# A two-layer hybrid backbone on eight cores: channel transforms gathered in one block, norm steps and owed sums moved

## The chip, the cores and the metric

The kernel runs on the 8 cores of one Trainium2 chip. Each core takes 4 of the 32 context sequences (1024 tokens) and one of the 8 latent sequences (1024 tokens), with all weights; nothing is exchanged between cores. The metric is the device time in microseconds of the slowest core.

## The reference, cut to what matters

Two layers over two groups of tokens, context (h = 0) and latent (h = 1). The even layer's mixer is a Fourier part beside an attention part, the odd layer's a short gated convolution; a ConvFFN follows each. Every part ends in an adaLN-gated residual and a layer norm.

```python
# layer 0
out = concat([fourier_mix(f), attn], axis=-1) @ w_out     # f, q, k, v = split(h @ w_in)
# layer 1
bg, cg, xin = split(h @ w_in, 3)
out = (bg * conv3_centred(cg * xin, conv_w)) @ w_out
# after each mixer and each FFN
x = layer_norm(ALPHA * x + gate * out, g, b)
# FFN
a, g = split(conv3_centred(h @ w_up, conv_w), 2)
out = (silu(g) * a) @ w_down
```

`fourier_mix` is a 2-D transform over the tokens and over 64 channels of a group. The kernel makes the token transform first (`dft_sample`), then the channel transform (`dft_channels`), of which one half of the output is a mirrored copy.

## The kernel before

Activations lie transposed: 128 channels on the partitions, 1024 tokens along the free dimension, 8 channel blocks for each half h. Each engine has its own program written out by hand, and `wait_ge` on named events ties them; an engine runs its own program strictly in that order. There is no scheduler. PSUM has 8 banks; two make a pair. `claim` on TensorE waits until the bank's earlier content has been read.

The stages in order: the opening and 16 QKV tiles (0 to 7 context, 8 to 15 latent), which carry the Fourier part along; the context attention of 16 units; the latent attention of 96 units, between which the context half's output projection, its norm statistics and its norm are placed by the unit's number; then FFNs, projections and mixers for the two halves by turns, and at the end the projection of the latent half's last FFN in blocks of 512, 256 and 256 tokens.

**F1_AT** says at which QKV tile TensorE makes which latent tile of the Fourier input (`f_tile(1, n, 7)`), the first of a tuple ahead of that tile's token transform, the others behind the transposes. **FILL_AT** puts the latent half's eight channel transforms (4 blocks, each plain and mirrored, all through bank 6), the transposes of tiles 6 and 7 and the last modulation slices between the units of the context attention.

**Norm generators.** A layer norm of 8 blocks is a generator (`post_norm`) that every engine advances one `step` at a time inside the following stage. On VectorE its steps are: negated mean and variance; their product; then for each block d the scaling by the inverse root, and the shift together with the output of the block before (which needs ScalarE's `h` of that block). On ScalarE: the square of the mean; the two functions of the inverse root; two empty steps; then for each block one step with `h`, which waits for VectorE's shift `n` of the same block, and one empty step.

**A mixer's channel block c** (`mixer_conv`): TensorE makes three parts (16 matmuls each); ScalarE copies part 1 (`xb`); VectorE multiplies it with part 0 (`u`); ScalarE scales (`cmid`); VectorE adds two taps and multiplies with part 2 (`cact`). Part p of block c takes pair (3c + p) mod 4, so part 1 of block c + 1 goes where part 0 of block c lay and waits for `u` of block c.

**Owed sums.** After a projection's last output block TensorE owes two matmuls for the mean and two for the squares (`mean_owed`, `squares_owed`); it makes them once the next output block is done, and VectorE's total sums (`zab`, `sab`) must be ready.

Of the kernel before, what the change touches and what calls it, by code (L numbers as in the profile page):

```python
# [100 lines left out]
F1_AT = {4: (0, 1), 5: (2, 3), 6: (4, 5), 7: (6, 7)}  # L101
# [60 lines left out]
FILL_AT = {0: ("tr", 6), 2: ("ch", 0, 0), 3: ("ch", 0, 1), 5: ("ch", 1, 0), 6: ("ch", 1, 1), 8: ("ch", 2, 0),  # L162
           9: ("ch", 2, 1), 11: ("ch", 3, 0), 12: ("ch", 3, 1), 14: ("tr", 7), 15: ("mod",)}
# [49 lines left out]
def emit(known):  # L213
# [119 lines left out]
    def tr_bank(h, i):  # L333
        return 6 if h == 1 and i >= 6 else 4 + i % 2

    def prompt_bank(jb):
        return (4, 5, 7)[jb % 3]

# [54 lines left out]
    def tensor_program(pe):  # L393
# [52 lines left out]
        def transposes(h, i):  # L446
            b = tr_bank(h, i)
# [71 lines left out]
        def qkv_pass():  # L519

            for g in range(16):
                h, i = divmod(g, 8)
                qkv_tile(h, i, ADA_AT.get(g))
                for n in F1_AT.get(g, ())[0:1]:
                    f_tile(1, n, 7)
# [7 lines left out]
                for n in F1_AT.get(g, ())[1:]:  # L533
                    f_tile(1, n, 7)
# [38 lines left out]
        def project(l, h, which, nK, late):  # L573

            nonlocal owed
            for b, (t0, n) in enumerate(blocks_of(l, h, which)):
# [4 lines left out]
                for d in range(8):  # L581
# [36 lines left out]
                    mean_owed()  # L618
                    squares_owed()
# [53 lines left out]
        def values_prompt(u):  # L673
# [3 lines left out]
            for n, kt in enumerate(ktiles):  # L677
                pe.wait_ge("v", 0, kt)
                pe.wait_ge("vones", 0)
                for a in range(2):  # L680
                    for t in range(2):
                        keys = pT[u % 4][:, a * 512 + n * nq + t * 128:a * 512 + n * nq + (t + 1) * 128]
                        ins = mm(bank(prompt_bank(u))[:, 65 * (2 * a + t):65 * (2 * a + t) + 65], keys,
# [21 lines left out]
        def turn_back(h, jb):  # L705
# [3 lines left out]
            ot = bank(prompt_bank(jb) if h == 0 else value_bank(jb)).bitcast(BF16)  # L709
# [4 lines left out]
        def fill(kind, *which):  # L714
            if kind == "tr":
                transposes(1, *which)
            elif kind == "ch":
                dft_channels(1, *which, 6)
            else:
                claim([6], ("modlast",))  # L720
                for s in (14, 15):
                    ada_mms(0, s, bank(6)[:, 6 * s - 84:6 * s - 78], s == 14)

        def attention_prompt():
            scores(0, 0, 0)
            scores(0, 1, 1)
            for u in range(16):
                claim([prompt_bank(u)], ("attn", 0, u))
# [5 lines left out]
                if u in FILL_AT:  # L734
                    fill(*FILL_AT[u])
# [31 lines left out]
        def attention_sample():  # L767
# [3 lines left out]
            for u in range(UNITS):  # L771
# [22 lines left out]
                if u in (OUT_END + 5, OUT_END + 8):  # L794
                    stats_half(0 if u == OUT_END + 5 else 1)
# [57 lines left out]
    def scalar_program(act):  # L853
# [68 lines left out]
        def qkv_pass():  # L922
            for g in range(16):
# [5 lines left out]
                if h == 0:  # L929
                    for n in F1_AT.get(g, ())[0:1]:  # L930
                        f_copy(1, n, 7)
# [5 lines left out]
                    for n in F1_AT.get(g, ())[1:]:  # L937
# [7 lines left out]
        def attention_prompt():  # L945

            for u in range(17):
                if u < 16:
                    exponential(0, u)
# [1035 lines left out]
```

## Time and profile before

| | us |
|---|---|
| median of 3 timed runs | 1670.93 |
| lowest, highest of them | 1527.47, 1789.79 |
| the profiled execution | 1525.2 |
| its span, slowest core | 1523.6 |
| spans of the 8 cores | 1518.8 to 1523.6 |
| TensorE busy | 1425.9 (94%) |
| VectorE, ScalarE, GpSimd busy | 1057.3, 655.4, 487.2 |
| mean granted TensorE clock | 0.978 of full |

The profiled execution took 1.6 us more than its span. The three timed runs lie far apart, and the profiled execution agrees with the lowest of them. Busy time of TensorE is not work at its peak; where it is without gaps, its own order and the granted clock set the time. PE is TensorE, DVE is VectorE, ACT is ScalarE and POOL is GpSimd.

### The profile page before, as it was taken

The numbers are of one execution on the slowest core, as the hardware profiler recorded it, in microseconds if no ns is written. First come the engines' busy times: TensorE is split into PE (matmuls) and PEld (weight loads), VectorE is DVE, ScalarE is ACT, GpSimd is POOL, SyncE is SP. The second block draws the span as 40 slices with busy tenths as digits, with TensorE's granted clock in tenths as the row PEclk, the third lists the DMA queues.
The fourth block names the chain that finished last, engine by engine and source line by source line (L and its number), as shares of the span: only waits on it lengthen the run. The fifth ranks groups of instructions, "written<-read, shape, count | busy, mean of one in ns | idle before, by whom it ended". The sixth has DMA issues, their size and how long they took to land.

```text
span 1523.6 us, 22245 instructions; the slowest of 8 cores (1518.8 to 1523.6 us)
## 1 busy us (share of the span) xinstructions
PE 1425.9 (94%) x8322; PEld 683.5 (45%) x8322; DVE 1057.3 (69%) x1127; ACT 655.4 (43%) x730; POOL 487.2 (32%) x385
## 2 busy tenths in 40 slices
PE   1789789889999999999999999999999999999996
PEld 0345444444444444444444444444444444444465
DVE  0267744588777697999524977977998525999557
ACT  0344578774444333555312423424555313444324
POOL 1135403203444432444331004005344332354322
PEclk9999889889999999999999999999999999999998
DMA  9967637976444533444544335334444533579202
GB/s 192 241 141 114 100 57 127 145 147 125 83 71 83 100 66 56 82 71 77 103 78 73 71 63 98 62 57 77 75 79 79 96 66 65 109 136 187 45 29 83
DMA packets 39769, 145.03 MB, mean 95 GB/s; under 512 B 5360, under 2 KB 9968, under 8 KB 39408
## 3 DMA queue, kind: packets, MB, share of 16 engines
q0 software_dynamic: 29584, 122.57, 47.2%
q1 hardware_dynamic: 10080, 21.05, 4.6%
q8 instruction: 68, 1.11, 0.3%
q14 instruction: 37, 0.30, 0.1%
HBM read 252.52 MB, written 9.44 MB: 172 GB/s over the span
## 4 chain that ended last, share of the span: by engine, by line
PE 85%; DVE 6%; DMA 4%; ACT 3%; issue 2%; POOL 0%; DVEq 0%; ACTq 0%; POOLq 0%
PE psall L404 84%; DMA slot<-w_ada 3%; DVE convr L1120 2%; DVE x L1120 1%; ACT convr L862 1%; DMA slot<-w_qkv 1%; ACT x L862 1%; DVE convr L1243 0%; DVE h L1126 0%; DVE x L1123 0%; DVE h L1129 0%; PE psall L711 0%; ACT rstd L862 0%; DVE x L1129 0%; ACT actr L862 0%
## 5 line engine op out<-in xcount | busy, mean ns | idle before, releaser
L404 PE MATMUL psall<-h,slot 128*128 128x512 bf16 x3840 | 843.5, 380 | 0.4 <-issue 0.4
L404 PEld LDWEIGHTS psall<-h,slot 128*128 128x128 bf16 x3840 | 372.0, 98 | 441.7 <-issue 3.8
L1123 DVE SCALAR_TENSOR_TENSOR convr<-psall,vec,convr 128x1023 f32<-128x1023 f32 (+1 forms) x352 | 447.2, 1280 | 70.0 <-ACT convr L862 51.1
L862 ACT ACTIVATE convr<-psall,vec 128x1024 f32<-128x1024 f32 x176 | 196.0, 1114 | 295.4 <-POOL actr L1675 152.3
L404 PE MATMUL psall<-actr,slot 128*128 128x512 bf16 (+1 forms) x1378 | 294.5, 376 | 2.4 <-DVE x L1123 2.4
L1123 DVE SCALAR_TENSOR_TENSOR x<-psall,dv,x 128x1024 f32<-128x1024 f32 (+2 forms) x88 | 86.9, 991 | 207.9 <-PE psall L404 207.8
L1675 POOL TENSOR_TENSOR actr<-convr 128x1024 bf16<-128x1024 f32 x88 | 208.4, 2368 | 26.5 <-ACT convr L862 23.0
L404 PEld LDWEIGHTS psall<-actr,slot 128*128 128x128 bf16 x1378 | 134.7, 98 | 160.8 <-issue 3.4
L862 ACT ACTIVATE convr<-x 128x1024 f32<-128x1024 f32 (+2 forms) x72 | 62.2, 866 | 265.2 <-DVE x L1123 256.7
L1657 POOL DMA_DIRECT2D slot<-w_up x88 | 51.3, 583 | 384.2 <-PE psall L404 373.9
L1120 DVE TENSOR_TENSOR x<-x,rstd 128x1024 f32<-128x1024 f32 (+2 forms) x160 | 168.0, 1068 | 3.0 <-ACT rstd L862 0.5
L1733 POOL TENSOR_TENSOR convr<-convr 128x1024 f32<-128x1024 f32 (+2 forms) x60 | 125.1, 2085 | 115.3 <-ACT convr L862 101.9
L862 ACT ACTIVATE x<-psall,negb 128x1024 bf16<-128x1024 f32 x112 | 120.7, 1116 | 21.7 <-PE psall L404 21.3
L862 ACT ACTIVATE convr<-convr 128x1024 f32<-128x1024 f32 (+1 forms) x120 | 99.3, 827 | 16.9 <-DVE convr L1123 15.2
L404 PE MATMUL psall<-slot,h 128*128 128x512 bf16 (+1 forms) x384 | 80.3, 366 | 15.3 <-DMA slot<-w_f 7.2
L404 PE MATMUL psall<-x 128*128 128x65 bf16 (+1 forms) x960 | 77.1, 248 | 9.4 <-ACT x L862 8.9
L862 ACT ACTIVATE convr<-psall 128x640 f32<-128x640 f32 (+2 forms) x56 | 39.2, 731 | 93.0 <-PE psall L404 77.4
L1120 DVE TENSOR_TENSOR convr<-convr,x 128x1024 f32<-128x1024 f32 (+5 forms) x60 | 62.9, 1048 | 6.6 <-DVE x L1123 2.0
L404 PEld LDWEIGHTS psall<-x 128*128 128x128 bf16 (+1 forms) x960 | 40.6, 101 | 59.6 <-issue 58.0
L862 ACT ACTIVATE h<-x,dv 128x1024 bf16<-128x1024 f32 x40 | 49.3, 1232 | 38.7 <-DVE x L1120 38.7
L404 PEld LDWEIGHTS psall<-slot,h 128*128 128x128 bf16 x384 | 37.7, 101 | 50.9 <-issue 25.6
L404 PE MATMUL psall<-actr,x 128*128 128x256 bf16 (+2 forms) x458 | 56.1, 281 | 0.1
(84 smaller groups left out, 749.2 us busy)
## 6 DMA issues: line engine op xcount, KB each, us to landing
slot<-w_up POOLq DMA_DIRECT2D x88, 512.0 KB, 5.6
slot<-w_ada POOLq DMA_DIRECT2D x32, 768.0 KB, 10.6
slot<-w_down POOLq DMA_DIRECT2D x25, 704.0 KB, 7.2
slot<-w_conv POOLq DMA_DIRECT2D x16, 768.0 KB, 7.5
x<-xT SPq DMA_DIRECT2D x16, 512.0 KB, 13.8
slot<-w_out POOLq DMA_DIRECT2D x16, 512.0 KB, 5.6
yT<-x SPq DMA_DIRECT2D x8, 512.0 KB, 5.7
x<-w_down POOLq DMA_DIRECT2D x5, 704.0 KB, 14.4
```

What stands on the lines that cost most here:

```text
L404: return pe.e.matmul(*a, **k)
L862: return act.e.activation(out=out, in_=in_, func=func, scale=scale, bias=bias)
L1120: return dve.e.tensor_tensor(out=out, in0=in0, in1=in1, op=op)
L1123: return dve.e.scalar_tensor_tensor(out=out, in0=in0, scalar=scalar, in1=in1, op0=op0, op1=op1)
L1657: pool.e.dma_start(out=slots[SLOT_OF[name]][:, 0:n], in_=src).then_inc(*C.inc("slot%d_in" % SLOT_OF[name], "w", *name))
L1675: return pool.e.tensor_tensor(out=out, in0=in0, in1=in1, op=ALU.mult)
L1733: pool.e.tensor_tensor(out=sacc[:, 0:n], in0=zsq[0][:, 0:n] if d == 1 else sacc[:, 0:n], in1=zsq[d % 2][:, 0:n], op=ALU.add).then_inc(*C.i ...
```

## The change

It has five parts.

1. Latent Fourier tiles are spread differently over tiles 4 to 7: the first one comes after tile 4's transposes, and tile 7 has three.
2. The latent half's channel transforms go ahead of the context attention, over banks 0 to 3. ScalarE takes the mirrored copies of blocks 1 and 3 from VectorE. The transposes and the last modulation slices also go ahead of the units, and these now use four output banks instead of three.
3. In the latent attention VectorE's `normalise` of a finished job goes ahead of the other work of its unit; the second half of the first norm's statistics goes one unit later; its root and all eight `normalise_first` go three units later.
4. In the mixers ScalarE takes 4 norm steps a channel block instead of 3, and VectorE takes 3 after the product instead of 2 (one more stands ahead of the taps, as it did).
5. In the last projection's blocks of 256 tokens the owed sums come after output block 1 instead of 0.

The two tables, in the head of the file:

```diff
-F1_AT = {4: (0, 1), 5: (2, 3), 6: (4, 5), 7: (6, 7)}
+F1_AT = {4: ((), (0,)), 5: ((1,), (2,)), 6: ((3,), (4,)), 7: ((5,), (6, 7))}
...
-FILL_AT = {0: ("tr", 6), 2: ("ch", 0, 0), 3: ("ch", 0, 1), 5: ("ch", 1, 0), 6: ("ch", 1, 1), 8: ("ch", 2, 0),
-           9: ("ch", 2, 1), 11: ("ch", 3, 0), 12: ("ch", 3, 1), 14: ("tr", 7), 15: ("mod",)}
```

TensorE, project:

```diff
                     ins.then_inc(*C.inc("pe_done", "pr", l, h, which, b, d))
-                    mean_owed()
-                    squares_owed()
+                    if n > 256 or d > 0:
+                        mean_owed()
+                        squares_owed()
```

TensorE, prompt attention:

```diff
+        def tiles_end():
+
+            for c in range(4):
+                dft_channels(1, c, 0, 2 * (c % 2))
+                dft_channels(1, c, 1, 2 * (c % 2) + 1)
+                if c == 1:
+                    transposes(1, 6)
...
         def attention_prompt():
+            tiles_end()
             scores(0, 0, 0)
             scores(0, 1, 1)
+            last_slices()
+            transposes(1, 7)
             for u in range(16):
-                claim([prompt_bank(u)], ("attn", 0, u))
+                claim([4 + u % 4], ("attn", 0, u))
                 if u + 2 < 16:
                     scores(0, u + 2, u % 2)
                 values_prompt(u)
                 if u > 0:
                     turn_back(0, u - 1)
-                if u in FILL_AT:
-                    fill(*FILL_AT[u])
             turn_back(0, 15)
```

TensorE, sample attention:

```diff
-                if u in (OUT_END + 5, OUT_END + 8):
+                if u in (OUT_END + 5, OUT_END + 9):
                     stats_half(0 if u == OUT_END + 5 else 1)
```

ScalarE, prompt attention:

```diff
+            for c in range(4):
+                b = 2 * (c % 2)
+                act.wait_ge("bd", 1, c, 0)
+                activate(hh[1][:, c, 0:512], bank(b), AF.Copy).then_inc(*C.inc("act_done", "fo", 1, c, 0))
+                if c % 2 == 1:
+                    act.wait_ge("bd", 1, c, 1)
+                    activate(hh[1][:, c, 512:513], bank(b + 1)[:, 0:1], AF.Copy)
+                    activate(hh[1][:, c, 513:1024], bank(b + 1)[:, 511:0:-1], AF.Copy).then_inc(
+                        *C.inc("act_done", "fo", 1, c, 1))
+            exponential(0, 0)
+            act.wait_ge("ada", 0, 15)
+            activate(mod[:, 0, 84:96], bank(6)[:, 0:12], AF.Copy).then_inc(*C.inc("act_done", "modlast"))
+            for u in range(1, 16):
+                exponential(0, u)
```

ScalarE, sample attention:

```diff
-                if u == OUT_END + 10:
+                if u == OUT_END + 13:
                     root_first()
```

ScalarE, mixer_conv:

```diff
                 activate(y, u, AF.Identity, scale=vslice("convc", 8 + c, 1)).then_inc(*C.inc("act_done", "cmid", h, c))
-                for _ in range(3):
+                for _ in range(4):
                     step(norm)
```

VectorE, end of the tiles:

```diff
             heads(15)
+            move_transposed(1, 6)
+            for c in (0, 2):
+                dve.wait_ge("bd", 1, c, 1)
+                b = bank(2 * (c % 2) + 1)
+                cp(hh[1][:, c, 512:513], b[:, 0:1])
+                cp(hh[1][:, c, 513:1024], b[:, 511:0:-1]).then_inc(*C.inc("dve_done", "fo", 1, c, 1))
+            move_transposed(1, 7)
```

VectorE, sample attention:

```diff
+                if u % 12 == 11:
+                    normalise(1, u // 12)
                 for d in range(8):
...
-                if u in (OUT_END + 6, OUT_END + 9):
+                if u in (OUT_END + 6, OUT_END + 10):
                     variance_half(0 if u == OUT_END + 6 else 1)
-                at = u - OUT_END - 11
+                at = u - OUT_END - 14
                 if at >= 0 and at % 3 == 0 and at // 3 < 8:
                     normalise_first(at // 3)
-                if u % 12 == 11:
-                    normalise(1, u // 12)
```

VectorE, mixer_conv:

```diff
-                for _ in range(2 if c > 0 else 3):
+                for _ in range(3):
                     step(norm)
```

**The order on the engines, at three places.** In these rows convr is the working region of a mixer's channel blocks, x1 and h1 the latent half's residual and modulated input, rstd the norm's factors and actr the products. ScalarE in the first mixer, before, from the norm's root to channel block 3:

```order
L862 ACTIVATE rstd<-rstd 128x1024
L862 ACTIVATE convr<-psall 128x1024
L862 ACTIVATE convr<-convr,vec 128x1024
L862 ACTIVATE h1<-x1,dv 128x1024 x2
L862 ACTIVATE convr<-psall 128x1024
L862 ACTIVATE convr<-convr,vec 128x1024
L862 ACTIVATE h1<-x1,dv 128x1024
L862 ACTIVATE convr<-psall 128x1024
```

The same place now:

```order
L860 ACTIVATE rstd<-rstd 128x1024
L860 ACTIVATE h1<-x1,dv 128x1024
L860 ACTIVATE convr<-psall 128x1024
L860 ACTIVATE convr<-convr,vec 128x1024
L860 ACTIVATE h1<-x1,dv 128x1024 x2
L860 ACTIVATE convr<-psall 128x1024
L860 ACTIVATE convr<-convr,vec 128x1024
L860 ACTIVATE h1<-x1,dv 128x1024 x2
```

Each copy of a projection's output (`convr<-psall`) opens a channel block. The first output step `h1<-x1` now stands ahead of block 1's copy, and two of them instead of two and one by turns stand between later copies.

VectorE at the same place, before, from block 1's product u to block 2's:

```order
L1120 TENSOR_TENSOR convr<-psall,convr 128x1024
L1120 TENSOR_TENSOR x1<-x1,rstd 128x1024
L1123 SCALAR_TENSOR_TENSOR convr<-convr,vec 128x4x255 x2
L1120 TENSOR_TENSOR actr<-psall,convr 128x1024
L1120 TENSOR_TENSOR x1<-x1,rstd 128x1024
L1126 TENSOR_SCALAR x1<-x1,vec 128x1024
L1120 TENSOR_TENSOR x1<-x1,rstd 128x1024
L1120 TENSOR_TENSOR convr<-psall,convr 128x1024
```

And now:

```order
L1121 TENSOR_TENSOR convr<-psall,convr 128x1024
L1121 TENSOR_TENSOR x1<-x1,rstd 128x1024
L1124 SCALAR_TENSOR_TENSOR convr<-convr,vec 128x4x255 x2
L1121 TENSOR_TENSOR actr<-psall,convr 128x1024
L1121 TENSOR_TENSOR x1<-x1,rstd 128x1024
L1127 TENSOR_SCALAR x1<-x1,vec 128x1024
L1121 TENSOR_TENSOR x1<-x1,rstd 128x1024 x2
L1127 TENSOR_SCALAR x1<-x1,vec 128x1024
L1121 TENSOR_TENSOR convr<-psall,convr 128x1024
```

Between the closing product of block 1 (`actr<-psall,convr`) and block 2's opening product there were three norm operations, and now there are five: two more, one tensor_tensor and one tensor_scalar.

TensorE from the last QKV tile's transposes into the prompt attention, before:

```order
L404 MATMUL psall<-actr 128x256 x12
L404 MATMUL psall<-actr,x1 128x65 x8
L454 MATMUL psall<-cbfs,convr 128x128 x6
L404 MATMUL psall<-actr 128x256 x4
L404 MATMUL psall<-actr,x1 128x65 x8
L711 MATMUL psall<-cbfs,convr 128x128 x2
L404 MATMUL psall<-actr 128x256 x4
L404 MATMUL psall<-actr,x1 128x65 x8
L711 MATMUL psall<-cbfs,convr 128x128 x2
L404 MATMUL psall<-actr,cbfs 128x511 x2
L404 MATMUL psall<-actr,cbfs 128x1
```

And now:

```order
L396 MATMUL psall<-actr,cbfs 128x511 x2
L396 MATMUL psall<-actr,cbfs 128x1
L396 MATMUL psall<-actr,cbfs 128x511 x2
L396 MATMUL psall<-actr,cbfs 128x1
L396 MATMUL psall<-actr,cbfs 128x511 x2
L396 MATMUL psall<-actr,cbfs 128x1
L396 MATMUL psall<-actr,cbfs 128x511 x2
L396 MATMUL psall<-actr,cbfs 128x1
L446 MATMUL psall<-cbfs,convr 128x128 x6
L396 MATMUL psall<-actr,cbfs 128x511 x2
L396 MATMUL psall<-actr,cbfs 128x1
L396 MATMUL psall<-actr,cbfs 128x511 x2
```

The channel transforms (`actr,cbfs 128x511`) stood between the units of the attention, one at a time, and now stand together ahead of the first scores, with tile 6's transposes after the fourth.

## Rows read from the trace of the kernel before

**Rows 1.** The page: the span, and the chain that ended last by engine.

```profile
span 1523.6 us, 22245 instructions; the slowest of 8 cores (1518.8 to 1523.6 us)
...
PE 85%; DVE 6%; DMA 4%; ACT 3%; issue 2%; POOL 0%; DVEq 0%; ACTq 0%; POOLq 0%
```

**Rows 2.** Waits of TensorE, 335 to 1524 us: us in total, times, longest us.

```profile
PE psall L404 <- DVE convr L1120: 4.2, 3, 2.6
PE psall L404 <- DVE x L1123: 2.4, 2, 1.2
```

**Rows 3.** Timeline of TensorE, first mixer: start, us, operation, idle before.

```profile
828.03 77.86 PE L404 MATMUL psall<-h,slot 128*128 128x512 bf16 x360
```

**Rows 4.** Timeline of VectorE, first mixer, channel blocks 0, 3 and 4.

```profile
838.83 2.55 DVE L1120 TENSOR_TENSOR x<-x,rstd 128x1024 f32<-128x1024 f32 x2
...
862.22 1.23 DVE L1120 TENSOR_TENSOR convr<-psall,convr 128x1024 f32<-128x1024 f32 x1
...
864.79 2.67 DVE L1123 SCALAR_TENSOR_TENSOR convr<-convr,vec 128x1020 f32<-128x1020 f32 x2 [0.21 <-ACT convr L862]
867.63 1.23 DVE L1120 TENSOR_TENSOR actr<-psall,convr 128x1024 bf16<-128x1024 f32 x1 [0.17 <-DVE convr L1123]
868.77 1.22 DVE L1120 TENSOR_TENSOR x<-x,rstd 128x1024 f32<-128x1024 f32 x1
...
870.63 1.22 DVE L1120 TENSOR_TENSOR x<-x,rstd 128x1024 f32<-128x1024 f32 x1
872.58 1.22 DVE L1120 TENSOR_TENSOR convr<-psall,convr 128x1024 f32<-128x1024 f32 x1 [0.73 <-ACT convr L862]
```

**Rows 5.** Timeline of ScalarE, first mixer, channel blocks 1 and 3 to 4.

```profile
840.38 1.02 ACT L862 ACTIVATE convr<-psall 128x1024 f32<-128x1024 f32 x1 [3.15 <-PE psall L404]
...
870.08 1.24 ACT L862 ACTIVATE h<-x,dv 128x1024 bf16<-128x1024 f32 x1 [4.26 <-DVE x L1120]
871.46 1.02 ACT L862 ACTIVATE convr<-psall 128x1024 f32<-128x1024 f32 x1
```

**Rows 6.** Timeline of TensorE, the QKV tiles, prompt tile 4.

```profile
90.37 2.29 PE L404 MATMUL psall<-slot,h 128*128 128x512 bf16 x5 [3.17 <-DVE h L1126]
```

**Rows 7.** Timeline of VectorE around the prompt attention.

```profile
174.75 1.03 DVE L1120 TENSOR_TENSOR convr<-convr 128x512 bf16<-128x512 f32 x2 [1.85 <-ACT x L862]
...
198.29 0.74 DVE L1129 CAST h<-psall 128x1 bf16<-128x1 f32 x2
```

**Rows 8.** Timeline of ScalarE around the prompt attention.

```profile
195.36 3.12 ACT L862 ACTIVATE x<-psall,negb 128x1024 bf16<-128x1024 f32 x3
...
204.49 4.18 ACT L862 ACTIVATE x<-psall,negb 128x1024 bf16<-128x1024 f32 x4 [0.60 <-PE psall L404]
```

**Rows 9.** TensorE in a stretch of the prompt attention: us, busy (count), granted clock, DMA share, GB/s.

```profile
176.00:182.00 6.00, 5.45 (x46) 0.50 0.58 92
```

**Rows 10.** Timeline of TensorE, sample attention.

```profile
239.68 0.38 PE L711 MATMUL psall<-cbfs,convr 128*128 128x128 bf16 x4 [1.59 <-DVE convr L1120]
...
286.94 0.38 PE L711 MATMUL psall<-cbfs,convr 128*128 128x128 bf16 x4 [2.00 <-DVE convr L1120]
...
301.85 2.26 PE L404 MATMUL psall<-x 64*128 64x512 bf16 x20 [3.75 <-ACT x L862]
```

**Rows 11.** Timeline of VectorE, sample attention.

```profile
302.21 2.55 DVE L1120 TENSOR_TENSOR x<-x,rstd 128x1024 f32<-128x1024 f32 x2
```

**Rows 12.** Timeline of TensorE, the last projection's blocks.

```profile
1470.08 2.56 PE L404 MATMUL psall<-actr,h 128*128 128x256 bf16 x22
...
1492.07 0.60 PE L404 MATMUL psall<-convr,cbfs 128*128 128x256 bf16 x2 [2.61 <-DVE convr L1120]
1492.51 4.23 PE L404 MATMUL psall<-actr,h 128*128 128x256 bf16 x22
```

**Rows 13.** VectorE in the last projection: us, busy (count), granted clock, DMA share, GB/s.

```profile
1473.00:1495.00 22.00, 20.73 (x38) 0.95 0.26 96
```

**Rows 14.** Timeline of VectorE, the last projection's last block.

```profile
1511.26 0.48 DVE L1123 SCALAR_TENSOR_TENSOR x<-psall,dv,x 128x256 f32<-128x256 f32 x1 [1.39 <-PE psall L404]
```

More of the change, by code:

```diff
@@ L523, in qkv_pass @@
                 qkv_tile(h, i, ADA_AT.get(g))
-                for n in F1_AT.get(g, ())[0:1]:
+                for n in F1_AT.get(g, ((), ()))[0]:
                     f_tile(1, n, 7)
@@ L532, in qkv_pass @@
                     transposes((g - 2) // 8, (g - 2) % 8)
-                for n in F1_AT.get(g, ())[1:]:
+                for n in F1_AT.get(g, ((), ()))[1]:
                     f_tile(1, n, 7)
@@ L708, in turn_back @@
             nt = jobs_of(h)[jb][2] // 128
-            ot = bank(prompt_bank(jb) if h == 0 else value_bank(jb)).bitcast(BF16)
+            ot = bank(4 + jb % 4 if h == 0 else value_bank(jb)).bitcast(BF16)
             for t in range(nt):
@@ L712, in turn_back, with last_slices @@
             ins.then_inc(*C.inc("pe_done", "ot", h, jb))
[L714 to L722, printed above, removed]
+        def tiles_end():
[4 more added lines that the diff above has]
+                    transposes(1, 6)
+        def last_slices():
+            claim([6], ("modlast",))
+            for s in (14, 15):
+                ada_mms(0, s, bank(6)[:, 6 * s - 84:6 * s - 78], s == 14)
         def attention_prompt():
+            tiles_end()
             scores(0, 0, 0)
             scores(0, 1, 1)
+            last_slices()
+            transposes(1, 7)
             for u in range(16):
-                claim([prompt_bank(u)], ("attn", 0, u))
+                claim([4 + u % 4], ("attn", 0, u))
                 if u + 2 < 16:
@@ L929, in qkv_pass @@
                 if h == 0:
-                    for n in F1_AT.get(g, ())[0:1]:
+                    for n in F1_AT.get(g, ((), ()))[0]:
                         f_copy(1, n, 7)
@@ L936, in qkv_pass @@
                         *C.inc("act_done", "Gb", 0, i))
-                    for n in F1_AT.get(g, ())[1:]:
+                    for n in F1_AT.get(g, ((), ()))[1]:
                         f_copy(1, n, 7)
@@ L945, in attention_prompt @@
         def attention_prompt():
-            for u in range(17):
-                if u < 16:
-                    exponential(0, u)
-                kind, *which = FILL_AT.get(u - 1, (None,))
-                if kind == "ch" and which[1] == 0:
-                    c = which[0]
-                    act.wait_ge("bd", 1, c, 0)
-                    activate(hh[1][:, c, 0:512], bank(6), AF.Copy).then_inc(*C.inc("act_done", "fo", 1, c, 0))
-                if kind == "mod":
-                    act.wait_ge("ada", 0, 15)
-                    activate(mod[:, 0, 84:96], bank(6)[:, 0:12], AF.Copy).then_inc(*C.inc("act_done", "modlast"))
+            for c in range(4):
[12 more added lines that the diff above has]
+                exponential(0, u)
         def exponential(h, u):
```

22 lines of the change are left out of this document (5 added, 17 removed).

## The prediction

> **What bounds the kernel now.** I read the page first [rows 1]: the chain that ended last lies on TensorE for 85% of the span, so what counts is where TensorE stands still or runs at half clock. Its waits come next. Behind 335 us only 6.6 us of them are left, 2.4 on the mixers' first output blocks and 4.2 on VectorE's total sums [rows 2]. So the long middle, mixers included, has nothing to win for TensorE and 1190 us of gapless work to lose. The rest of its waits lie ahead of 335 us, in the QKV tiles [rows 6], the context attention [rows 7 to 9] and the latent attention [rows 10, 11], and in the last projection [rows 12 to 14].
>
> **Mixers' norm steps (part 4).** This is the term that decides. First TensorE's own pace: 360 matmuls in 77.86 us [rows 3] make 0.216 us each, 3.46 us for a part of 16 and 10.36 us for a channel block of three. Counted back from the row's end, part 1 of blocks 3, 4, 5 and 6 starts at 857.4, 867.8, 878.2 and 888.5 us. That part waits for `u` of the block before. VectorE starts `u` of blocks 3 and 4 at 862.22 and 872.58 [rows 4], 10.36 apart, so `u` of block 2 started at 851.9; an operation takes 1.2 and I allow 0.1 for the signal. TensorE has 857.4 - 851.9 - 1.3 = 4.2 us in hand.
>
> Now the new order. ScalarE's fourth step in a block is a step with `h`. In block 0 it puts the first `h` ahead of block 1's copy, and from block 1 on it puts a second `h` ahead of the next copy, which waits for the second shift of that block on VectorE. VectorE's product `cact` is then followed by shift and output (from 868.77 to 870.63: 1.86), scaling (until the shift can start: 1.33, from two such operations in 2.55 of which the second takes 1.22), and the shift for which `h` waits. So these steps stand in one ring, on two engines:
> - `u` to the taps 2.57 (862.22 to 864.79), taps to `cact` 2.84, `cact` to the first shift 1.14, shift and output 1.86, scaling 1.33 [rows 4]
> - shift to `h` 1.31 (868.77 to 870.08), `h` to the copy 1.38, copy to `u` 1.12 (871.46 to 872.58) [rows 4, 5]
>
> The sum is 13.55 us for a block for which TensorE takes 10.36. Before, the last `h` waited for the first shift behind `cact`, the ring had neither the 1.86 nor the 1.33, and the same sum gave 10.36: it just fitted. Three intervals have the long ring (`u` of 1 to 2, 2 to 3, 3 to 4); block 4 has only one `h` left. Ahead of them the first `h` waits for the first shift, which ends at 838.83 + 2.55 = 841.38, and the copy comes at 841.47 + 1.38 = 842.85 instead of 840.38 [rows 4, 5]: 2.47 late. `u` of blocks 2, 3 and 4 comes 5.7, 8.9 and 12.0 us late, and less the 4.2 in hand TensorE is behind by 1.5, 4.7 and 7.8 us. It waits three times, for 1.5, 3.2 and 3.1, and never gets it back, since it is the bound behind. The other claims (`cact` two blocks back, the copy one block back) come later than that only by less. The second mixer has the same operations at the same pace. Term: +15.6 us. What the denser steps give (a norm finished a block or so earlier) is worth nothing: no row of TensorE waits for it.
>
> **Latent Fourier tiles (part 1).** At tile 4 TensorE stands 3.17 us for VectorE's modulated input [rows 6]. Now the token transform and the transposes go first and fill part of the wait; tile 5 starts some 3.1 us earlier. But one tile less was made by then (8 matmuls, 1.7 at 0.216 each), and tile 7's three need one more copy out of the one bank, which I estimate at 0 to 0.9 of waiting. Gain 0.5 to 1.4; I take 0.8.
>
> **Channel transforms ahead (part 2).** What starts the context attention is VectorE, in both kernels: its last heads end at 174.75 + 1.03 = 175.8 [rows 7]. Until then TensorE's early scores gain nothing; now they are not made at all, because banks 1 and 3 wait for mirrored copies of which block 0's stands behind those heads. From 175.8 on: the transposes' copy and the mirrored copy, 0.74 each at most [rows 7]; three transforms of 1023 columns at the half clock that the stretch shows [rows 9], 0.85 each and signals; scores, 0.5. The first exponential comes at about 180.9. Sixteen at 1.04 (3.12 for three [rows 8]) with 0.2 of gaps where TensorE runs at half clock, and 1.5 to 2 for the modulation copy and slower first units, end near 200; the last output takes 2.4 more until the latent attention's first exponential, near 202. It was 204.49 [rows 8]. The copies that ScalarE takes cost it two times some 0.7, and they lie in its idle time. Gain 2.5, bounds 0 (TensorE at half clock for twice as long) and 4 (no half clock behind 180). If the cover fails and VectorE's two copies come one behind the other with the transforms between, that is the 0.
>
> **Latent attention (part 3).** Three waits of TensorE [rows 10]. The 1.59 at the third job goes: `normalise` no longer stands behind a residual and two sums, and ScalarE's exponentials, which bound this stage, get 1.7. The 2.00 at the sixth job only moves: the copy back now stands behind the total sums, two operations of 1.2, and TensorE waits for that one instead. The 3.75 behind the root goes, but the root comes later by three units and the statistics by one, so VectorE's eight norm blocks start at about 302.2 + 1.3 in the old time. They fill VectorE for 31 us (3.36 each, two jobs' normalisation between), and it ends at about 333.4, while TensorE's long stretch of [rows 2] began at 335 before. So VectorE is late next, and of 3.75 only 0.3 to 1.7 is left. Gain 2.3 for the part, bounds 1 and 4.
>
> **Owed sums later (part 5).** From block 0 to 1 TensorE waits for nothing, yet the sums come one output block later: 22 matmuls, 2.56 from 1470.08, less the overlap: 2.2 us. VectorE, 20.73 of 22 us busy there [rows 13], has nothing to do in them, so everything of it shifts by 2.2, the next total sums too. From block 1 to 2 TensorE stood 2.61 and then ran 22 matmuls in 4.23 instead of 2.56, at half clock [rows 12]. Now it has one more block to do, and waits about 2.3 in three pieces. VectorE's second block then runs without the waits on TensorE, and the last output is summed at 1509.6 instead of 1511.26 [rows 14]. The difference is 1.7; with bounds of 0 (the clock falls again and costs 1.67) and 2, I take a gain of 1.5.
>
> **Sum.** -0.8 - 2.5 - 2.3 - 1.5 + 15.6 = +8.5 on the profiled execution's 1525.2: **1533.7 us**. The median of the runs shown, 1670.93, is no base for it: the three lie 17% apart, and the lowest, 1527.47, is what the profile explains. I forecast for executions like that one.
>
> **The rivals.**
> - *The ring does not stop TensorE.* For it: the norm's work is the same in sum, and VectorE has less of it in the later blocks. Against: the 4.2 in hand are used up after two rings, and TensorE does not wait for blocks 6 and 7. It gives 1525.2 - 7.1 = 1518.1 us, faster. From 10.36 + 4.2/3 = 11.8 us a ring down it would hold but for the late start.
> - *The stalls halve the clock.* A gap of 2.61 was followed by a block at half clock that cost 1.67 [rows 12]. Each mixer has two waits over 3 us; of the first one's price most is taken out of the second wait. Two to four such prices, +3.3 to +6.7: about 1539 us. The Trainium skill, "TensorE: Matmul & The Clock Gate", section "HAM oscillation - how this bites in real kernels", says that a kernel whose gaps are long enough starts again at half clock behind every one of them; by it this rival would be the likelier one.
> - *The gains ahead of 335 us fail.* VectorE still opens the context attention, TensorE's half clock reaches further, and the latent attention ends by VectorE's norm. Only 1.7 + 0.5 stay: 1525.2 + 15.6 - 2.2 - 1.5 = 1537 us.
> - *The clock stays halved through blocks 2 to 5 of both mixers*, with a ring of 13.55 against 20.7 of half-clocked TensorE: 2 x 4 x 10.36 = 83 us more, above 1600. The work would be gapless then, and gapless stretches here run at full clock.
>
> **How the numbers follow.** Forecast 0.57, no stall 0.15, halved clock 0.15, gains fail 0.10, clock stays halved 0.02, something over 2% faster 0.01. The range takes in the first, third and fourth, and from the second its edge, where the gains are larger than I take them or one stall of two fails: 1519 to 1544 us. A measurement of this kernel tells 2%, 30 us, from no change: faster 0.01, same 0.96, slower 0.03.
>
> **What would show it.** In the profile after: three waits of TensorE in each mixer, on VectorE's `convr` operation, of 1.5, 3.2 and 3.1, and `u` 13.5 apart for blocks 1 to 4; ScalarE's `h` behind each mixer copy waiting for `x`. The context attention's first exponential near 181 and the latent's near 202. No wait of 1.6 at the third job's turn, one of about 2 before the sixth job's values. The last output of VectorE 12.3 us ahead of the end, as before. The forecast is wrong if `h` can run before its second shift, or if TensorE is not behind by block 4.

## The result, and the profile after

Over six runs each, the kernel before took 1527.68 us in the median and the changed kernel 1535.88: 8.2 us more. The ratio is 1.0058 with a 95% interval of 1.0042 to 1.0074, which is 8.9 us. The forecast's difference was +8.5; its time, 1533.7, lies 2.2 below the 1535.88, because it started from one execution of 1525.2. (Of the three runs of before that stood ahead of the prediction, two were in a slower state of the chip, which made their median 1670.93.) The profiled execution of the changed kernel took 1535.27 us.

A sum can come out right over terms that do not, so I went by stages. This table is worked out from TensorE's timelines: the time from one landmark to the next, in us, median of the eight cores.

| stretch | before | after | forecast of the difference |
|---|---|---|---|
| first context transform to the end of the last tile's channel transform (part 1) | 96.05 | 96.53 | -0.8 |
| to the first scores of the latent attention (part 2) | 38.02 | 34.97 | -2.5 |
| to the first matmul of the feed-forward (part 3) | 132.27 | 130.64 | -2.3 |
| to the first mixer | 485.19 | 487.05 | 0 |
| first mixer, up to its first output block | 92.03 | 98.92 | +7.8 |
| from there, up to the same point of the second mixer | 112.75 | 119.68 | +7.8 |
| from there to TensorE's end (part 5) | 486.48 | 484.36 | -1.5 |

The first three rows scatter without any change in them: over the kernels of the experiments that leave a row's part alone, its median lies between 96.1 and 97.2, 37.5 and 38.0, 131.2 and 132.8. So part 1's 0.8 could hardly be seen here, part 2's 2.5 can. The fourth row is not only scatter. The 832 matmuls that open the feed-forward took 179.5 to 179.7 us on five of the eight cores before, and 181.4 or more on all eight now. Core 1 before, then core 6 of the changed kernel, and that core's granted clock (third number from the right) in the row's first microseconds, which is the lower of its two levels:

```profile
334.76 179.74 PE L404 MATMUL psall<-h,slot 128*128 128x512 bf16 x832
```

```profile
331.16 182.10 PE L396 MATMUL psall<-h,slot 128*128 128x512 bf16 x832
```

```profile
331.40:335.80 4.40, 4.40 (x11) 0.50 0.98 290
```

On core 1 before, the clock in the same microseconds was 1.00. What precedes it is the last wait of the latent attention, below. Taken together, the third and fourth rows are 623.75 us before and 623.74 after, in the median of the cores (scatter one or two us): no gain of part 3 is to be seen.

The page of the changed kernel answers to [rows 1]: the share of VectorE in the chain is up from 6% to 9%, that of TensorE down from 85% to 79%.

```profile
span 1533.7 us, 22240 instructions; the slowest of 8 cores (1529.2 to 1533.7 us)
...
PE 79%; DVE 9%; ACT 4%; DMA 4%; issue 3%; POOL 0%; DVEq 0%; ACTq 0%; POOLq 0%
```

The first mixer on TensorE, where [rows 3] had 360 matmuls in one piece. The columns are start, duration, operation and, in brackets, the idle time before it with what ended it:

```profile
824.84 29.52 PE L396 MATMUL psall<-h,slot 128*128 128x512 bf16 x136
855.21 10.52 PE L396 MATMUL psall<-h,slot 128*128 128x512 bf16 x48 [0.85 <-DVE convr L1121]
868.52 11.89 PE L396 MATMUL psall<-h,slot 128*128 128x512 bf16 x48 [2.79 <-DVE convr L1121]
881.83 27.79 PE L396 MATMUL psall<-h,slot 128*128 128x512 bf16 x128 [1.42 <-DVE convr L1121]
```

Three waits, all on VectorE's `convr`, one channel block (48 matmuls) apart. From 824.84 to the end of the last row it is 84.78 us, against 77.86. Of the 6.9 more, 5.1 are the waits; 1.4 are the third piece, whose 48 matmuls took 11.89 instead of 10.52, part of them at half clock; the rest is the restarts. The operation for which TensorE waits is `u`, the opening product of a channel block, on VectorE (the answer to [rows 4]):

```profile
840.54 1.23 DVE L1121 TENSOR_TENSOR convr<-psall,convr 128x1024 f32<-128x1024 f32 x1 [2.35 <-ACT convr L860]
...
853.84 1.23 DVE L1121 TENSOR_TENSOR convr<-psall,convr 128x1024 f32<-128x1024 f32 x1 [1.62 <-ACT convr L860]
...
867.15 1.23 DVE L1121 TENSOR_TENSOR convr<-psall,convr 128x1024 f32<-128x1024 f32 x1 [1.63 <-ACT convr L860]
...
880.46 1.23 DVE L1121 TENSOR_TENSOR convr<-psall,convr 128x1024 f32<-128x1024 f32 x1 [1.63 <-ACT convr L860]
...
890.57 1.23 DVE L1121 TENSOR_TENSOR convr<-psall,convr 128x1024 f32<-128x1024 f32 x1
```

Three intervals of 13.3 and then one of 10.1, where before all were 10.36. The wait in each bracket is on ScalarE's copy, and ScalarE (the answer to [rows 5]) shows why that copy is late:

```profile
838.28 1.24 ACT L860 ACTIVATE h<-x,dv 128x1024 bf16<-128x1024 f32 x1 [4.24 <-DVE x L1121]
839.43 1.00 ACT L860 ACTIVATE convr<-psall 128x1024 f32<-128x1024 f32 x1
...
861.71 1.24 ACT L860 ACTIVATE h<-x,dv 128x1024 bf16<-128x1024 f32 x1 [5.39 <-DVE x L1121]
864.90 1.24 ACT L860 ACTIVATE h<-x,dv 128x1024 bf16<-128x1024 f32 x1 [1.95 <-DVE x L1121]
866.04 1.00 ACT L860 ACTIVATE convr<-psall 128x1024 f32<-128x1024 f32 x1
```

A second `h` (864.90) stands between the first one and the copy (866.04) and waits for VectorE's second shift. The copy's own operand is long there: TensorE began the 16 matmuls that make it at 855.21.

Ahead of 335 us, TensorE's waits in the latent attention (the answer to [rows 10]):

```profile
237.69 0.64 PE L396 MATMUL psall<-x 128*128 128x65 bf16 x16 [2.16 <-DVE h L1130]
...
284.35 0.60 PE L396 MATMUL psall<-x 128*128 128x65 bf16 x8 [1.90 <-DVE h L1130]
...
299.44 0.74 PE L396 MATMUL psall<-x 64*128 64x512 bf16 x10 [2.21 <-ACT x L860]
...
331.70 0.38 PE L704 MATMUL psall<-cbfs,convr 128*128 128x128 bf16 x4 [1.33 <-DVE convr L1121]
```

They sum to 7.6 us. Before, on the core of [rows 10], the three waits shown there and one more at the stage's end made 8.7 (a fifth of 1.20 stood on this core alone):

```profile
334.88 0.38 PE L711 MATMUL psall<-cbfs,convr 128*128 128x128 bf16 x4 [1.32 <-DVE convr L1120]
```

That last wait was 1.32 or 1.33 on all eight cores before. Core 3, shown above, is the only one that kept it so; on the seven others it is now 2.5 to 2.6, as on core 0:

```profile
331.26 0.38 PE L704 MATMUL psall<-cbfs,convr 128*128 128x128 bf16 x4 [2.61 <-DVE convr L1121]
```

So on those the waits sum to 8.6 to 8.9, as much as before. The wait at the third job is still there, only for another operation: `h`, the copy back, instead of `convr`, the normalised heads. VectorE in those microseconds:

```profile
233.33 0.69 DVE L1121 TENSOR_TENSOR convr<-psall,convr 128x512 bf16<-128x512 f32 x1
233.94 0.74 DVE L1124 SCALAR_TENSOR_TENSOR x<-psall,dv,x 128x512 f32<-128x512 f32 x1
...
235.99 1.22 DVE L1121 TENSOR_TENSOR convr<-convr,x 128x1024 f32<-128x1024 f32 x1
237.13 0.42 DVE L1130 COPY h<-psall 128x512 bf16<-128x512 bf16 x1
```

`normalise` (233.33) is now first, but the copy back (237.13) stands behind a residual and two sums, where `normalise` stood before.

The last projection (the answer to [rows 12]):

```profile
1499.22 2.56 PE L396 MATMUL psall<-actr,h 128*128 128x256 bf16 x22 [0.26 <-DVE x L1124]
1502.47 2.56 PE L396 MATMUL psall<-actr,h 128*128 128x256 bf16 x22 [0.69 <-DVE x L1124]
1506.03 0.60 PE L396 MATMUL psall<-convr,cbfs 128*128 128x256 bf16 x2 [1.00 <-DVE convr L1121]
```

One wait of 2.61 and a block at half clock (4.23) have become 0.26, 0.69 and 1.00, and every block takes 2.56.

### The profile page after: what moved, and what is told of

It reads as the page before. It is cut to its first block, busy times and chain, and to the rows that moved or that the text cites. A ratio compares the mean times of both kernels' runs of the same rounds, so it can differ in the third digit from the quotient of the medians.

```text
span 1533.7 us, 22240 instructions; the slowest of 8 cores (1529.2 to 1533.7 us)
## 1 busy us (share of the span) xinstructions
PE 1430.9 (93%) x8322; PEld 684.9 (45%) x8322; DVE 1057.4 (69%) x1123; ACT 657.2 (43%) x734; POOL 489.2 (32%) x385
## 4 chain that ended last, share of the span: by engine, by line
PE 79%; DVE 9%; ACT 4%; DMA 4%; issue 3%; POOL 0%; DVEq 0%; ACTq 0%; POOLq 0%
PE psall L396 79%; DMA slot<-w_ada 4%; DVE x L1121 3%; DVE convr L1121 2%; ACT convr L860 2%; ACT x L860 1%; DVE convr L1124 1%; DVE actr L1121 1%; DVE x L1124 0%; DVE convr L1244 0%; PE psall L704 0%; DVE x L1127 0%; ACT rstd L860 0%; ACT actr L860 0%; DVE x L1130 0%
## 5 line engine op out<-in xcount | busy, mean ns | idle before, releaser
L396 PE MATMUL psall<-x 128*128 128x65 bf16 (+1 forms) x960 | 80.5, 255 | 10.8 <-ACT x L860 6.6
## 6 DMA issues: line engine op xcount, KB each, us to landing
slot<-w_ada POOLq DMA_DIRECT2D x32, 768.0 KB, 10.4
```

The source lines that it names most:

```text
L396: return pe.e.matmul(*a, **k)
```

## The experiments

Eleven kernels. Those with a ratio were timed several times against the kernel before on the same chip; the others are one execution each, read by its stages.

**The mixers' steps alone (`mixer_only`).** The kernel before with part 4 and nothing else, ScalarE's line first and then VectorE's:

```diff
-                for _ in range(3):
+                for _ in range(4):
...
-                for _ in range(2 if c > 0 else 3):
+                for _ in range(3):
```

> The kernel before with part 4 (the mixers' norm steps) alone. Theory (a ring of ScalarE and VectorE, 13.55 us a channel block against TensorE's 10.36, stops TensorE three times in each mixer): from a mixer's first matmul to the wait on its first output block 98.9 us instead of 92.0 in both mixers, three waits of about 0.9, 2.8 and 2.8 in each, and 1527.7 + 13.8 = 1541.5 us in all. Rival (the loss of the changed kernel comes from elsewhere, as from the clock in the attention, and the mixers' waits only take time that would be lost later): both intervals within 1 us of 92.0 by the next stage, and a time within 3 us of the kernel before.

It took 1543.74 us against 1531.24, ratio 1.0096 (1.0067 to 1.0125): by the ratio 14.7 us more. The stages say 98.92 and 119.68 us, the same numbers as in the changed kernel, so 6.9 for each mixer, 13.8 in all. All waits of TensorE on `convr` behind 335 us (total, times, longest), where [rows 2] had 4.2, 3 and 2.6:

```profile
PE psall L404 <- DVE convr L1120: 13.5, 9, 2.8
```

**The rest without it (`no_mixer`).** The changed kernel with these two lines as before.

> The changed kernel with the mixers' steps as they were, so parts 1, 2, 3 and 5. Theory: the other four parts give 5.5 to 6 us together, so 1535.9 - 13.8 = 1522 us, and no wait of TensorE inside the mixers. Rival (the gains ahead of 335 us come only because the mixers take their stalls, or the parts do not add): 1527 us or more.

Both mixers are back at 92.03 and 112.75 us: the loss sits in these two lines. The time was 1529.45, ratio 0.9992 (0.998 to 1.0005): no gain, where I had expected 1522 and where parts 2 and 5 show 3.0 and 2.1 in the stages of cores 0 to 3. On this chip cores 4 to 7 set the time in both kernels, and they gained less (see the last section).

**The wait out of the copy's way (`copy_first`).** This is the changed kernel, so the two `mixer_only` lines stay, with as many norm steps. Only ScalarE takes one of its four steps behind the next block's copy; the first two lines stand right behind that copy:

```diff
+                if c > 0:
+                    step(norm)
...
-                for _ in range(4):
+                for _ in range(3):
```

> The changed kernel, where ScalarE takes one of its four norm steps of a channel block behind the next block's copy instead of ahead of it; VectorE's order, steps and work stay as in the changed kernel. Theory (the ring through the last h): the copy no longer waits for the second shift, VectorE alone then sets u, 11.7 us apart over three blocks, which is 4.0 late in all and under the 4.2 to 4.8 that TensorE has in hand; no wait of TensorE inside the mixers, 1522 us. Rival (it is VectorE's two more operations in a block that stop TensorE, not ScalarE's wait): the waits stay at 2 us or more for each of blocks 3 and 4, 1530 us or more.

`u` of blocks 2, 3 and 4 on VectorE (core 3):

```profile
851.30 1.22 DVE L1123 TENSOR_TENSOR convr<-psall,convr 128x1024 f32<-128x1024 f32 x1
...
862.89 1.22 DVE L1123 TENSOR_TENSOR convr<-psall,convr 128x1024 f32<-128x1024 f32 x1
...
874.49 1.22 DVE L1123 TENSOR_TENSOR convr<-psall,convr 128x1024 f32<-128x1024 f32 x1
```

They come 11.6 us apart, counted from block 1's at 839.71, longer than TensorE's 10.36. Over the three intervals that is 3.7 us late, under the 4.2 that TensorE has in hand: the mixers take 92.03 and 112.76, and behind 335 us TensorE waits only for the first output blocks and in the last projection, as in the changed kernel:

```profile
PE psall L396 <- DVE x L1126: 3.5, 4, 1.2
PE psall L396 <- DVE convr L1123: 2.5, 2, 1.5
```

So neither the number of steps in a block nor VectorE's load cost anything in the mixers. The cost was one instruction that waits, placed ahead of one that could go. The time was 1530.13, ratio 0.9996 (0.9978 to 1.0013); here too I had expected 1522.

**Part 1 alone (`tiles_only`).** The kernel before with the changed kernel's table and its uses on TensorE and ScalarE:

```diff
-F1_AT = {4: (0, 1), 5: (2, 3), 6: (4, 5), 7: (6, 7)}
+F1_AT = {4: ((), (0,)), 5: ((1,), (2,)), 6: ((3,), (4,)), 7: ((5,), (6, 7))}
```

> The kernel before with part 1 (the latent Fourier tiles' places) alone. From the first context transform to the end of the last tile's channel transform the kernel before takes 95.8 to 97.0 us on its 8 cores (median 96.05). The prediction's term: 0.8 us less. Rival (the third tile at tile 7 gives back what the earlier start of tile 5 wins, because its two tiles share a bank): 96 to 97, no gain or up to 0.5 lost, with a wait of about 0.8 for ScalarE's copy at tile 7.

1527.39 us against 1528.87. The tiles take 96.05 us in both: no gain. The wait at tile 4 is shorter, 1.0 to 2.7 and under another name, and on all eight cores a new one stands at tile 7, on the copy out of the one bank:

```profile
117.18 1.89 PE L404 MATMUL psall<-slot,h 128*128 128x512 bf16 x8 [0.84 <-ACT actr L862]
```

**Part 2 alone (`prompt_only`).** The kernel before with the functions `tiles_end` and `last_slices`, the copies that belong to them and the banks of the context attention.

> The kernel before with part 2 (channel transforms ahead) alone. From the last tile to the first latent scores the kernel before takes 37.5 to 38.6 us. Theory (units without transforms run at ScalarE's pace, the gap in front of the latent attention shrinks, the mirrored copies are hidden): 35.0, so 3.0 less, the same as in the changed kernel. Rival (part of that comes from other parts): 36 or more.

The stretch from the last tile to the latent attention's scores takes 35.3 us instead of 38.0: a gain of 2.7 in the median, and 2.4 to 3.1 on six of the eight cores. The execution as a whole took 1539.92 us, with cores 4 and 5 at mean granted clocks of 0.954 and 0.948 against 0.975 on the first die, so its total says nothing.

**Part 3 alone (`sample_only`).** The kernel before with `normalise` first, the second half of the statistics one unit later and the norm three units later in `attention_sample`.

> The kernel before with part 3 (the latent attention's order on VectorE) alone. From the first latent scores to the first FFN matmul the kernel before takes 130.7 to 134.1 us (median 132.3). The prediction's term: 2.3 less. What the changed kernel's trace suggests (at the third job the copy back waits behind the residual and two sums in the place of the normalisation, as at the sixth, and TensorE waits for it there): 130.6, some 1.5 less, of it nothing at the third job, with a wait of TensorE of 2.2 us there on the copy.

1528.46 against 1528.87, and the stage took 133.5 us against 132.3, which is within its scatter: no gain, where I had expected 1.5. Both waits stand as in the changed kernel, and the one at the stage's end is 2.5 or more on seven of the eight cores:

```profile
242.42 0.64 PE L404 MATMUL psall<-x 128*128 128x65 bf16 x16 [2.16 <-DVE h L1129]
...
290.88 0.40 PE L404 MATMUL psall<-x 128*128 128x65 bf16 x8 [1.90 <-DVE h L1129]
```

**The copy back early too (`back_early`).** As `sample_only`, and for the first six jobs the copy back directly behind `normalise`:

```diff
-                if u % 12 == 0 and 0 < u < 72:
-                    put_back(1, u // 12 - 1)
...
                     normalise(1, u // 12)
+                    if u < 71:
+                        put_back(1, u // 12)
```

> Part 3 alone, and for the first six jobs of the latent attention VectorE copies the turned output back directly behind its normalisation, ahead of the residual and the sums of that unit. Theory (part 3 only moved the wait from the normalisation to the copy back): TensorE's waits of 2.2 us at the third job and 1.9 at the sixth fall under 0.8 each, and from the first latent scores to the first FFN matmul it takes 1.5 to 3 us less than with part 3 alone (median 133.5), 130.5 to 132. Rival (VectorE's eight norm blocks set the stage's end, so an earlier job changes nothing but when they start): both waits go, and the interval stays within 0.7 us of 133.5.

The stage took 128.5 us: 3.8 less than before and 5.0 less than `sample_only`, more than I had expected. With the feed-forward and the rest up to the first mixer it is 2.5 less than before (621.26 against 623.75), as the first 832 matmuls took 180.8 us or more on every core here too. That gain holds: the three kernels with the early copy have 621.2 to 621.3 there, the ten others 623.7 to 626.8. The wait at the third job is gone, and of the 1.90 at the sixth 0.35 is left. The wait at the end of the stage is the longer one of `sample_only`, with VectorE busy on the norm just ahead of it, as the prediction had it for the change:

```profile
287.48 0.40 PE L404 MATMUL psall<-x 128*128 128x65 bf16 x8 [0.35 <-DVE h L1129]
...
334.77 0.58 PE L711 MATMUL psall<-cbfs,convr 128*128 128x128 bf16 x4 [2.61 <-DVE convr L1120]
```

The whole execution took 1525.21 against a median of 1528.21.

**Part 5 alone (`last_only`)** and **for the last block only (`last_b2`)**. The sums moved behind output block 1 for both blocks of 256 tokens, as the change does, or for the last of them:

```diff
-                    mean_owed()
-                    squares_owed()
+                    if n > 256 or d > 0:
+                        mean_owed()
+                        squares_owed()
```

In `last_b2` the condition is `b < 2 or d > 0`.

> The kernel before with part 5 (owed sums one block later) alone. From the wait on the second mixer's first output block to TensorE's end the kernel before takes 486.5 us. Theory (2.2 us later start of the first block's norm, a stall and its half clock saved at the second): 484.4, 2.1 less. Rival (the gain needs the other parts): 486 or more.

> Part 5 only for the last block: the sums owed by the first block (512 tokens) are made after output block 0 as in the kernel before, those owed by the second after output block 1. Theory (the later start of the first norm shifts VectorE, which is full there, by 2.2 us, and costs TensorE three waits of 2.0 together before the last block): from the wait on the second mixer's first output block to TensorE's end 482.5 us against 484.7 with part 5 and 486.4 without. Rival (TensorE's half clock or VectorE's own work bounds the last block anyway): 484 or more.

From the second mixer's landmark to TensorE's end it is 486.5 us before, 484.7 with the first (on all eight cores) and 482.5 with the second (on all eight). The whole executions took 1527.01 and 1525.16. The difference of 2.2 is the block from 0 to 1, where TensorE waited for nothing and the sums were put off all the same. In `last_b2` the two blocks that had the half clock between them run as one piece:

```profile
1490.73 4.97 PE L404 MATMUL psall<-actr,h 128*128 128x256 bf16 x44
1495.93 0.60 PE L404 MATMUL psall<-convr,cbfs 128*128 128x256 bf16 x2 [0.24 <-DVE convr L1121]
```

**The parts that pay, together (`best_a`), and with the denser steps (`best_b`).** `best_a` is part 2, part 3 with the early copy back, and part 5 for the last block only; tiles and mixers are as before. `best_b` adds part 4 as in `copy_first`.

> Part 2, part 3 with the early copy back and part 5 for the last block alone, mixers and Fourier tiles as before. Theory: 3.0 from the channel transforms, 4 from the last blocks, 0 to 2 from the latent attention, nothing else: 7 to 9 us under the kernel before, a ratio of 0.994 to 0.9955. Rival (the slowest of eight cores is set by chance stretches of lower clock and of late loads, which hide most of it): 0.997 to 1.000.

> The kernel before it in this list, and the mixers with the denser steps of the changed kernel and ScalarE's copy ahead of its last h. Theory (with the ring open the denser steps cost nothing and give nothing): the same as the kernel before it within 0.1%, mixers of 92.0 us to their first output block. Rival (they finish a norm earlier and that is worth something, or VectorE's fuller blocks cost): more than 1.5 us of difference either way.

`best_a` took 1517.44 us in the median of five runs (1516.23 to 1518.67) against 1528.21: ratio 0.9932 (0.9919 to 0.9944), faster than both kernels, and by more than the 7 to 9 us that I had expected. `best_b` took 1518.76, ratio 0.9938 (0.9925 to 0.9952): the same. So the denser steps give nothing even where they cost nothing. By stages `best_a` has 35.4 us for the stretch of part 2, 128.1 for that of part 3 and 482.1 for the last, together 11 us below the kernel before, of which the feed-forward's first matmuls give back some 2; the ratio makes it 10.4. Its slowest core:

```profile
span 1514.7 us, 22110 instructions; the slowest of 8 cores (1511.5 to 1514.7 us)
```

## Why the prediction was right or wrong

The difference was forecast as +8.5 and came as +8.2 (by the ratio 8.9), but two of the five terms failed, and misses of both signs cancelled. The steps that failed are "The 1.59 at the third job goes" in part 3 and "Gain 0.5 to 1.4" in part 1.

**Part 4: the mechanism was right, the size 1.8 us too large.** It gave 13.8 (`mixer_only`, and the changed kernel's own stages), against a term of 15.6. The three waits are where the prediction put them and `copy_first` shows their cause. The step of the sum that was off is "`h` to the copy 1.38", taken from [rows 5]. Before, that interval held a little idle time; in the closed ring the copy follows `h` by 1.14 (864.90 to 866.04). Ring: 13.31, not 13.55; first copy 2.24 late, not 2.47 (839.43, with the mixer starting 3.19 earlier than in [rows 3], against 840.38). `u` of block 4 is then 2.24 + 3 x 2.95 = 11.1 late instead of 12.0, and less the 4.2 in hand it is the measured 6.9. The rival that the ring does not stop TensorE had the right test (hold below 11.8 us a ring): it is what `copy_first`, at 11.6, does.

**The halved clock came, and cost almost nothing.** Behind the second wait of the first mixer TensorE ran the first 2.8 us of the next block at half clock, which made the block 1.4 us longer (11.89 against 10.52):

```profile
868.60:871.20 2.60, 2.60 (x7) 0.50 0.02 6
```

But the operation that it waits for next comes at VectorE's pace, so the third wait became 1.42 instead of 2.8. So it went in 15 of the 16 mixers of the changed kernel's eight cores. Only a lowered clock behind the last wait is paid; that happened in the other one, the second mixer of core 3. TensorE there:

```profile
974.89 10.52 PE L396 MATMUL psall<-h,slot 128*128 128x512 bf16 x48 [0.88 <-DVE convr L1121]
988.20 10.52 PE L396 MATMUL psall<-h,slot 128*128 128x512 bf16 x48 [2.79 <-DVE convr L1121]
1001.52 29.22 PE L396 MATMUL psall<-h,slot 128*128 128x512 bf16 x128 [2.79 <-DVE convr L1121]
```

128 matmuls took 29.22 here and 27.79 in the first mixer, and this core's stretch was 121.1 us instead of 119.7. The rival counted two to four prices as lost; the first is absorbed, as the prediction said in part, and the second was seldom due. The Trainium skill ("TensorE: Matmul & The Clock Gate", section "HAM oscillation — how this bites in real kernels") describes a kernel whose matmuls start again at the lower clock behind every one of its waits. Of the 17 waits of 2.8 us in the 16 mixers the trace agrees with that at 16, not at 988.20.

**Part 3 failed: 2.3 forecast, nothing measured** (623.75 and 623.74 us up to the first mixer). The step is "The 1.59 at the third job goes". Of the sixth job the prediction said that the wait only moves to the copy back, which stands behind the sums. The third job has the same code and the same order of operations, and I did not apply the reasoning there: the copy back, which TensorE needs right behind `normalise`, now stood behind the sums. Both jobs wait (2.16 and 0.68 + 1.90 in `sample_only`), and `back_early`, which moves the copy back as well, shows the gain that was there. The second half of the part came near: the root's 3.75 became 2.0 to 2.2, and the wait at the stage's end rose from 1.33 to some 2.5 on seven of eight cores, together 4.7 against 5.1. But the prediction did not count that 1.33 was there already, nor what followed: the feed-forward's first 832 matmuls now lose 1.7 us or more to the lowered clock on all eight cores, against three before. In the 48 core traces without part 3 these took 179.5 to 179.7 us 23 times, in the 56 with it never.

**Part 1 failed: 0.8 forecast, 0 measured** (`tiles_only`), within a scatter of the size of the forecast. "Gain 0.5 to 1.4" rests on "tile 5 starts some 3.1 us earlier". TensorE met another wait on VectorE instead, ahead of the transposes, 0.5 shorter on the core shown (core 3 of the changed kernel):

```profile
89.16 0.49 PE L446 MATMUL psall<-cbfs,convr 128*128 128x128 bf16 x6 [2.67 <-DVE convr L1130]
```

Tile 5 started 25.2 us behind the first context transform, against 27.3 on the core of [rows 6]: 2.1 earlier, and 1.7 of that is the one Fourier tile less. The wait on the one bank at tile 7 (0.84, for which I had allowed 0 to 0.9) took the rest and more. VectorE reached tile 4's input at the same time in both, 20.7 us behind that transform.

**Part 2: 3.0 against 2.5.** The first exponential of the context attention came at 180.65 (forecast 180.9), the latent one's at 201.46 (forecast near 202), with the tiles ending at 165.3 us against 165.2 on the core of [rows 8]. The order of the chain was right and its two times a little high.

**Part 5: 1.8 (alone) to 2.1 (in the changed kernel) against 1.5.** The last sum of VectorE stands 12.55 us ahead of the end; 12.3 was forecast. Both halves of the reasoning are shown by themselves: the shift costs 2.2 where there was no wait, and `last_b2`, which leaves that half out, gains 4.0.

The stages of parts 4, 2, 5 and 1 give 13.8 - 3.0 - 2.1 + 0.5 = +9.2 us (the 0.5 is no more than scatter), and part 3 nothing; the ratio says +8.9. Against the forecast's terms, the mixers were 1.8 lower and the tiles and the latent attention 3.6 higher, the other two 1.1 lower: misses of both signs that cancel to under 1 us. That 8.5 met 8.2 to 8.9 is in part luck.

**Open.** That filling tile 4's wait gains so little because VectorE sets the pace was read from rows, not tried with a shorter VectorE. Why TensorE's clock fell behind one wait of 2.79 and not behind another was not tried, nor was part 3 with the end of the stage left as before, so that the longer last wait brings the lowered clock is shown side by side and not by a change of that wait alone.

## What to carry to other kernels

When steps of a slow side job are dealt out among the steps of a pipeline, write down the ring that each queue closes: an operation that waits, placed ahead of one that is ready, adds everything it waits for to the ring, and the ring may exceed the bound engine's pace only as often as its time in hand allows. When an operation is moved forward to end a wait, look at which operation the waiting engine needs right after it, since the wait may just take that name. Put work off only at the places where somebody waits for it: the same two lines gained 4.0 us at one block and lost 2.2 at the one before. And when a change leaves a wait longer at the end of a stage, look at the first matmuls of the next one too: part 3's own stage looked 1.6 us shorter, and the stage behind it was 1.9 us longer.

## What the runs showed of the hardware

The same wait of TensorE did not always have the same consequence: behind 2.79 us at 868.52 the next 48 matmuls took 11.89 us, behind 2.79 us at 988.20 they took 10.52, on the same core in one execution. The second is the exception: behind the same wait of the second mixer they took 11.96 to 12.10 us on the seven other cores.

A core can lose more by itself than the change is about. In the profiled execution of `copy_first`, a gapless stretch of 680 matmuls took 8 us longer on core 7 than on core 3. TensorE on core 3:

```profile
1280.58 146.93 PE L396 MATMUL psall<-h,slot 128*128 128x512 bf16 x680
```

The same stretch on core 7:

```profile
1281.47 155.01 PE L396 MATMUL psall<-h,slot 128*128 128x512 bf16 x680
```

And 100 us within it on core 7, busy all through (busy time and count, granted clock, DMA share, GB/s), with a clock of 0.95 (the prediction took it that gapless stretches here run at full clock; this one did not):

```profile
1300.00:1400.00 100.00, 100.00 (x443) 0.95 0.76 143
```

Cores 0 to 5 of that execution had spans of 1514.9 to 1520.8 us and cores 6 and 7 of 1527.1 and 1529.0. The time is that of the slowest core, so a gain of some 5 us that the stages of parts 2 and 5 show was not seen in the ratio of that kernel, nor in that of `no_mixer`. Over the executions behind the ratio of `no_mixer`, the spans of cores 0 to 3 fell from 1521.5 to 1518.3 us in the mean, about those 5.1 less the 1.9 that the stage of the feed-forward lost, and those of cores 4 to 7 from 1525.6 to 1523.7, and the slowest core was one of the last four every time, before and after.
